# A hybrid streaming encoder trunk on eight cores: five output tiles moved to consecutive up pairs, weight requests moved earlier, two down tiles computed together, filler matmuls removed

### What does this kernel compute?

```python
def layer(x, pool_buf, conv_buf, ffn_buf, offset, w_in, pool_mix, ..., w_up, ffn_conv_w, w_down):
    h = rmsnorm(x, g_pre_mix)
    z = h @ w_in                                   # (T, 2048) = [v | B | C | u]
    ...
    pooled, new_pool = multiscale_pool(v, pool_buf, offset)      # trailing means over 2, 4, 8, 16
    ya = jnp.einsum('btgc,gcd->btgd', pooled..., pool_mix) * pool_scale
    conv_out, new_conv = causal_dwconv(gc * u, conv_buf, conv_w) # 3 taps
    yb = gb * conv_out
    mix = jnp.concatenate([head_rmsnorm(ya, 4, g_pool_out),
                           head_rmsnorm(yb, 8, g_conv_out)], axis=-1) @ w_out
    x = x + rmsnorm(mix, g_post_mix)
    h = rmsnorm(x, g_pre_ffn)
    up, new_ffn = causal_dwconv(h @ w_up, ffn_buf, ffn_conv_w)   # 1024 -> 2 x 2816, 3 taps
    f = (jax.nn.silu(up[..., :D_FF]) * up[..., D_FF:]) @ w_down  # 2816 -> 1024
    x = x + rmsnorm(f, g_post_ffn)
```

### What does the change do?

Output tiles 12 to 16 stand behind up pairs 1, 2, 3, 4 and 5, and the norms that follow them are moved with them. The output weights' slots are given back after pair 5 (`O_FREED`), and the doubled weight requests stand at pairs 6 to 9. The last two down tiles of block a, and those of block b in all layers but the last, are computed together by `down_two`, weight unit by weight unit, and the slot of each unit is given back when both tiles have read it. Their residuals and norms are moved into the next stage. Requests for weights are moved: eight in parts 20 to 23 of the z stage, and ten or eleven around the last two down tiles. At the start the filler matmuls and their memset are gone, and the order of squares, roots, turns, copies and weight requests for the first six input tiles is changed. Left out below are helper tables, the engine that copies a turned tile and the list of stores.

```diff
--- before.py
+++ after.py
@@ -149,7 +149,6 @@
 NPART = 24
 FIRST = 6
 TURNED = 8
-WARM = (24, 4, 5, 14)
 NU = 78
 
 
@@ -171,11 +170,11 @@
 
 MIX_STEPS = [(12, 13, 14, 15, 16, 17, 18, 19, 20, 21, 22, 23)] + [(10, 11, 12, 13, 14, 15, 16, 17, 19, 20, 22, 23)] * 3
 NMIX = 12
-UP_STEPS = {1: 12, 3: 13, 5: 14, 7: 15, 9: 16}
-O_FREED = 10
-UP_TWO = (12, 13, 14, 15, 16, 17, 18, 19)
-UP_POSTS = {0: (11,), 2: (12,), 4: (13,), 6: (14,), 8: (15,), 10: (16,)}
-UP_NORMS = {0: (10,), 1: (11,), 3: (12,), 5: (13,), 7: (14,), 9: (15,), 11: (16,)}
+UP_STEPS = {1: 12, 2: 13, 3: 14, 4: 15, 5: 16}
+O_FREED = 6
+UP_TWO = (6, 7, 8, 9)
+UP_POSTS = {0: (11,), 2: (12,), 3: (13,), 4: (14,), 5: (15,), 6: (16,)}
+UP_NORMS = {0: (10,), 1: (11,), 3: (12,), 4: (13,), 5: (14,), 6: (15,), 7: (16,)}
 
 
 def out_tile(l, p):
@@ -200,7 +199,7 @@
 def late_squares(l, p):
     if l == 0:
         return [("i", 0, t) for t in INIT_STEPS.get(p, ())]
-    return [(l - 1, "d", 15)] if p == 5 else []
+    return [(l - 1, "d", DB_TILES[p - 6])] if p in (4, 5) else []
 
 
 def late_norms(l, p):
...
@@ -565,10 +564,6 @@
                     m = pe.i.matmul(bank(2 * k + kt // 4, kt % 4 * 128, kt % 4 * 128 + p),
                                     src.ap(kt * 128, kt * 128 + 128, p), ident.ap(0, p, p), start=True, stop=True)
                 m.then_inc(T_MM.h, T_MM.up(u))
-
-            def spin(n):
-                for _ in range(n):
-                    pe.i.matmul(bank(0, 0, 368), ones128.ap(0, 128), sqp[1].ap(0, 368), start=True, stop=True)
 
             def z_product(l, p, m):
                 ci, j = PARTS[l][p]
@@ -663,6 +658,33 @@
                 if give_back:
                     release[q] = (O_MM, u)
 
+            def down_two(us, ks):
+
+                l = us[0][0]
+                blk, src, base = ("a", act_a, 0) if us[0][2] < 8 else ("b", act_b, HB)
+                for u, k in zip(us, ks):
+                    pairs_of[u] = k
+                    own(2 * k, D_POST, u)
+                    own(2 * k + 1, D_POST, u)
+                for ui in range(NPAIR // 2):
+                    q = unit_no(l, "d" + blk, ui)
+                    pe.wait_ge(W_IN[W_SLOT[q]], q)
+                    w = wslot[W_SLOT[q]]
+                    for u, k in zip(us, ks):
+                        a, p = tile_col(u[2])
+                        for kt in (2 * ui, 2 * ui + 1):
+                            pe.wait_ge(P_GATE, (l, blk, kt))
+                            for hf in range(2):
+                                c0 = kt % 2 * D + hf * 512
+                                m = pe.i.matmul(bank(2 * k + hf, 0, 512), src[kt].ap(a - base, a - base + p),
+                                                w.ap(c0, c0 + 512), start=kt == 0, stop=kt == NPAIR - 1)
+                        if ui == NPAIR // 2 - 1:
+                            m.then_inc(O_MM.h, O_MM.up(u))
+                            release[q] = (O_MM, u)
+                        elif u == us[1]:
+                            m.then_inc(D_UNIT.h, D_UNIT.up(q))
+                            release[q] = (D_UNIT, q)
+
             def last_product(u, k):
                 l, _, t = u
                 a, p = tile_col(t)
@@ -716,11 +738,9 @@
                 if t_:
                     release[q] = (U_MM, (l, "b", i, 1))
 
-            pe.wait_ge(D_INIT, "spin")
             for t in range(3):
-                spin(WARM[t])
                 turn(("i", 0, t), t + 1)
-            spin(WARM[3])
+            turn(("i", 0, 3), 2)
             for l in range(L):
                 for p in range(NPART):
                     z_product(l, p, 0)
@@ -729,16 +749,15 @@
                             turn(u, 3)
                     z_product(l, p, 1)
                     if l == 0 and p == 0:
-                        turn(("i", 0, 3), 2)
                         turn(("i", 0, 4), 3)
                     z_product(l, p, 2)
+                    if l == 0 and p == 0:
+                        turn(("i", 0, 5), 2)
                     if p >= 2:
                         mean_squares(l, p - 2)
                     z_product(l, p, 3)
                     if p:
                         pool_mix(l, p - 1)
-                    if l == 0 and p == 0:
-                        turn(("i", 0, 5), 2)
                     for u in out_tile(l, p):
                         out_product(u, 3)
                 mean_squares(l, NPART - 2)
@@ -751,17 +770,20 @@
                     for u in up_tiles({k: (t,) for k, t in UP_STEPS.items()}, l, i):
                         out_product(u, UP_PAIRS[turn_of % 4])
                         turn_of += 1
-                for t in DA_TILES:
-                    down_product((l, "d", t), UP_PAIRS[turn_of % 4], t == DA_TILES[-1])
+                for t in DA_TILES[:-2]:
+                    down_product((l, "d", t), UP_PAIRS[turn_of % 4], False)
                     turn_of += 1
+                down_two([(l, "d", t) for t in DA_TILES[-2:]], [UP_PAIRS[(turn_of + k) % 4] for k in range(2)])
                 for i in range(NPAIR):
                     up_product_b(l, i, 0)
                     up_product_b(l, i, 1)
-                for t, k in zip(DB_TILES, DB_PAIRS):
-                    if (l, "d", t) == LAST:
-                        last_product(LAST, k)
-                    else:
-                        down_product((l, "d", t), k, t == DB_TILES[-1])
+                for t, k in zip(DB_TILES[:-2], DB_PAIRS):
+                    down_product((l, "d", t), k, False)
+                if l + 1 < L:
+                    down_two([(l, "d", t) for t in DB_TILES[-2:]], DB_PAIRS[-2:])
+                else:
+                    down_product((l, "d", DB_TILES[-2]), DB_PAIRS[-2], False)
+                    last_product(LAST, DB_PAIRS[-1])
 
         ua_pair = {}
 
@@ -934,11 +956,12 @@
 
             act.wait_ge(D_INIT, 0)
             act.i.activation(out=b_cst[:, 195:196], in_=epsv.ap(0, 1), func=AF.Square)
-            for t in range(FIRST - 2):
+            for t in range(4):
                 squares_pre(("i", 0, t))
             turned_copy(("i", 0, 1), 2)
-            turned_copy(("i", 0, 2), 3)
             squares_pre(("i", 0, 4))
+            squares_pre(("i", 0, 5))
+            turned_copy(("i", 0, 3), 2)
             for l in range(L):
                 if l:
                     act.wait_ge(VEC_IN[1], 1)
...
@@ -986,19 +1007,23 @@
                     silu(l, "a", i)
                     if i == SAMPLE_PAIR:
                         sample_in((l, "o", 16))
-                for t in DA_TILES[:-1]:
+                for t in DA_TILES[:-2]:
                     squares_post((l, "d", t))
                     squares_pre((l, "d", t))
+                squares_post((l, "d", DA_TILES[-2]))
                 squares_post((l, "d", DA_TILES[-1]))
                 for i in range(NPAIR):
-                    up_taps_b(l, i, 0)
-                    if i == 0:
-                        squares_pre((l, "d", DA_TILES[-1]))
-                    up_taps_b(l, i, 1)
+                    for t_ in range(2):
+                        up_taps_b(l, i, t_)
+                        if i == 1:
+                            squares_pre((l, "d", DA_TILES[t_ - 2]))
                     silu(l, "b", i)
-                for t in DB_TILES[:-1]:
+                for t in DB_TILES[:-2]:
                     squares_post((l, "d", t))
                     squares_pre((l, "d", t))
+                squares_post((l, "d", DB_TILES[-2]))
+                if l == L - 1:
+                    squares_pre((l, "d", DB_TILES[-2]))
                 squares_post((l, "d", DB_TILES[-1]))
             last_squares_pre(LAST)
             last_scale(LAST)
@@ -1166,7 +1191,6 @@
                 m.then_inc(D_UTAP.h, D_UTAP.up((l, "b", i, t_, 1)))
 
             dve.i.memset(ones128.ap(0, 128), 1.0 / 128)
-            dve.i.memset(sqp[1].ap(0, 368), 0.0).then_inc(D_INIT.h, D_INIT.up("spin"))
             dve.i.memset(ident.ap(0, 128), 1.0).then_inc(D_INIT.h, D_INIT.up("id"))
             dve.i.memset(onesblk.ap(0, 128), 0.0).then_inc(D_INIT.h, D_INIT.up("blk"))
             dve.wait_ge(D_INIT, "blk")
@@ -1183,13 +1207,14 @@
             dve.i.memset(halfv.ap(0, 1), -0.5)
             dve.i.memset(epsv.ap(0, 1), EPS).then_inc(D_INIT.h, D_INIT.up(0))
             pre_norm(("i", 0, 0))
+            turned_copy(("i", 0, 0), 1)
             pre_norm(("i", 0, 1))
             pre_norm(("i", 0, 2))
-            turned_copy(("i", 0, 0), 1)
             pre_norm(("i", 0, 3))
+            turned_copy(("i", 0, 2), 3)
             pre_norm(("i", 0, 4))
-            turned_copy(("i", 0, 3), 2)
             pre_norm(("i", 0, 5))
+            turned_copy(("i", 0, 4), 3)
             v3 = b_vec[:, :].rearrange("p (l c) -> p l c", l=L)
             for l in range(L):
                 if l < 2:
@@ -1200,19 +1225,22 @@
                                         ALU.mult).then_inc(D_VEC.h, D_VEC.up(l))
                     dve.wait_ge(D_VEC, l)
                 for p in range(NPART):
```

(93 more changed lines are left out.)

### What does the profiler show before the change?

How to read it: one execution, slowest core, us unless ns; L and a number is a source line. 1 busy time by engine, 2 the same in 40 slices (tenths; PEclk the granted TensorE clock), 3 DMA queues, 4 the chain that set the end, 5 groups by cost and what they waited for, 6 DMA issues and landing times.

```text
span 2684.0 us, 44875 instructions; the slowest of 8 cores (2665.7 to 2684.0 us)
## 1 busy us (share of the span) xinstructions
PE 2638.0 (98%) x14419; PEld 1409.5 (53%) x14591; DVE 1856.2 (69%) x1991; ACT 1327.3 (49%) x2240; POOL 1214.9 (45%) x1773
## 2 busy tenths in 40 slices
PE   8999999999999989999999999999999999999998
PEld 5554445664655434566465544456546554445653
DVE  6988755774688856577468887457747888746764
ACT  5775433552567533355256754245426665424542
POOL 5874433442666433344266644234426754424431
PEclk9999999999999999999999999999999999999999
DMA  8779867744836996764483678486456476938432
GB/s 209 165 145 176 169 121 157 130 72 123 166 99 130 126 160 134 149 132 71 115 181 96 141 159 168 109 178 96 71 138 143 118 169 139 171 90 173 72 71 88
DMA packets 221366, 356.98 MB, mean 133 GB/s; under 512 B 141584, under 2 KB 142736, under 8 KB 221136
## 3 DMA queue, kind: packets, MB, share of 16 engines
q0 software_dynamic: 45504, 164.12, 37.6%
q1 hardware_dynamic: 175488, 189.71, 28.4%
q10 hardware_dynamic: 144, 0.26, 0.0%
HBM read 415.79 MB, written 69.84 MB: 181 GB/s over the span
## 4 chain that ended last, share of the span: by engine, by line
PE 89%; SPq 4%; DVE 2%; DMA 2%; issue 1%; POOL 1%; ACT 1%; DVEq 0%; POOLq 0%; ACTq 0%
PE psum_all L713 24%; PE psum_all L657 22%; PE psum_all L692 18%; PE psum_all L583 14%; PE psum_all L629 7%; SPq L1549 2%; DMA sb_sm<-sb_hs 1%; SPq L1530 1%; PE psum_all L653 1%; PE psum_all L604 0%; PE psum_all L606 0%; PE psum_all L596 0%; DVE sb_hs L1020 0%; PE psum_all L678 0%; DVE sb_r L1089 0%
## 5 line engine op out<-in xcount | busy, mean ns | idle before, releaser
L1410 POOL TENSOR_TENSOR sb_r<-sb_r 128x1024 bf16<-128x1024 f32 (+1 forms) x176 | 426.6, 2424 | 694.4 <-DVE sb_r L1165 389.0
L713 PE MATMUL psum_all<-sb_h,sb_w 128*128 128x366 bf16 x4224 | 656.5, 317 | 0.0
L692 PE MATMUL psum_all<-sb_h,sb_w 128*128 128x512 bf16 x2760 | 614.6, 381 | 15.9 <-DVE sb_r L1154 9.0
L657 PE MATMUL psum_all<-sb_w,sb_r 128*128 128x512 bf16 x2713 | 595.8, 379 | 3.5 <-issue 0.6
L713 PEld LDWEIGHTS psum_all<-sb_h,sb_w 128*128 128x128 bf16 x4224 | 408.6, 97 | 247.8
L583 PE MATMUL psum_all<-sb_h,sb_w 128*128 128x364 bf16 (+3 forms) x3072 | 489.2, 313 | 3.0 <-ACT sb_h L835 1.3
L692 PEld LDWEIGHTS psum_all<-sb_h,sb_w 128*128 128x128 bf16 x2816 | 275.7, 98 | 348.9 <-issue 22.9
L657 PEld LDWEIGHTS psum_all<-sb_w,sb_r 128*128 128x128 bf16 x2772 | 270.8, 98 | 327.4 <-issue 1.6
L583 PEld LDWEIGHTS psum_all<-sb_h,sb_w 128*128 128x128 bf16 x3072 | 298.9, 98 | 170.9 <-issue 8.5
L1161 DVE SCALAR_TENSOR_TENSOR sb_r<-psum_all,sb_vec,sb_r 128x1092 f32<-128x1092 f32 (+2 forms) x224 | 244.4, 1109 | 146.6 <-ACT sb_r L925 146.6
L1299 POOL TENSOR_TENSOR sb_ss<-sb_ss,sb_cst 128x1 f32<-128x1 f32 (+1 forms) x287 | 65.3, 228 | 570.8 <-ACT sb_tp L795 294.0
(11 more groups left out here) (99 smaller groups left out, 2274.3 us busy)
## 6 DMA issues: line engine op xcount, KB each, us to landing
sb_w<-wts POOLq DMA_DIRECT2D x312, 512.0 KB, 9.8
res<-sb_x SPq DMA_DIRECT2D x112, 512.0 KB, 4.2
sb_x<-res SPq DMA_DIRECT2D x112, 512.0 KB, 5.2
sb_x<-xp SPq DMA_DIRECT2D x32, 512.0 KB, 8.8
sb_g<-gains SPq DMA_DIRECT2D x16, 512.0 KB, 9.4
yp<-sb_x SPq DMA_DIRECT2D x15, 512.0 KB, 3.3
sb_h<-sb_hs SPq DMA_TRANSPOSE x120, 3.2
res<-sb_x SPq DMA_DIRECT2D x7, 256.0 KB, 5.0
```

What stands on the lines that cost most here:

```text
L657: m = pe.i.matmul(bank(2 * k + hf, 0, 512, p), src[kt].ap(a - base, a - base + p), w.ap(c0, c0 + 512), start=kt == 0, stop=kt == NPAIR - 1)
L692: m = pe.i.matmul(bank(ua_pair[l, i, t_] * 2 + c, 0, 512), w.ap(c0, c0 + 128), hv[kt].ap(512 * c, 512 * c + 512), start=kt == 0, stop=kt = ...
L713: m = pe.i.matmul(bank(k, 0, CB + 2), w.ap(c0, c0 + 128), hv[kt].ap(a - 2, a + CB), start=kt == 0, stop=kt == KT - 1)
L1410: pool.i.tensor_tensor(dst, b_r[:, g:g + n], b_r[:, v:v + n], ALU.mult).then_inc(P_GATE.h, P_GATE.up((l, blk, i)))
```

### How fast was the old version?

| | us |
|---|---|
| three timed runs | 2709.69, 2795.88, 2678.3 |
| median of them | 2709.69 |
| the profiled execution's own time | 2685.83 |
| its span, slowest core (core 2) | 2684.0 |
| span of the other seven cores | 2665.7 to 2668.8 |
| TensorE busy in the span | 2638.0 (98%) |
| TensorE weight load | 1409.5 (53%) |
| VectorE busy | 1856.2 (69%) |
| ScalarE busy | 1327.3 (49%) |
| GpSimd busy | 1214.9 (45%) |
| mean granted TensorE clock, core 2 | 0.995 |
| mean granted TensorE clock, other cores | 0.997 to 0.998 |

### What was predicted before the run?

TensorE's matmul stream was taken as the bound, busy 2638 of 2684 us. Small layer terms either way and the start summed to about +3 us on 2678 to 2710 us: likeliest 2692 us, 2670 to 2720 us 8 times in 10.

### What happened to the run time?

Run time went up by 1.7%.

| | before | changed |
|---|---|---|
| median of four runs, us | 2723.49 | 2740.48 |
| lowest, us | 2678.30 | 2724.41 |
| profiled execution, us | 2685.83 | 2724.41 |
| its slowest core, us | 2684.0 (core 2) | 2722.6 (core 1) |
| its fastest core, us | 2665.7 | 2672.9 |

The ratio of the changed kernel to the kernel before is 1.0166, with a 95% interval of 1.0115 to 1.0216: slower by 1.7%. The ratio and not the medians tells the effect, since some executions of any kernel here are disturbed (the cores of one die run at a lower clock) and only the ratio leaves these out.

A forecast was written before the change was run, and what follows sets the result against it.

The forecast's parts named there:

- add slack to weight transfers: Steady layer: output weights given back after pair 5, earlier requests and paired down tiles win 0 to 2 us per layer.
- a disturbance: One layer of one core took 674.1 us, 17.4 us more; judged not curable by the order of the work.
- The row of tiles: Up pairs 1 to 5, each with an output tile: VectorE's 9.2 us keeps up with TensorE's 10.4 us.
- The deferred norms: Norms of the two down tiles, moved to the next stage: a loss of 0 to 2 us per layer.
- The start: Kernel start without 47 fillers: slow projection matmuls cost 5 us, fewer early requests and earlier turning return perhaps 2 us.
- The prediction's strongest rival: Every layer: VectorE backlog at pair 0 and doubled tiles at stage ends stop TensorE some 14 us; slower over 2%: 0.03.

### Why was the prediction wrong?

The prediction said 2692 us, 2670 to 2720, and no change. The kernel became 1.7% slower (ratio 1.0166, interval 1.0115 to 1.0216), and its three lowest executions lay between 2724 and 2742 us, above the range.

**The main cause.** The weights are asked for earlier: eight units instead of four in the last parts of the z stage, and the rest of the catching up in four doubled requests right behind the output tiles, where it had been eight of them later on. They meet SyncE's transposes, stores and loads of token tiles on the same DMA engines. With this alone put into the kernel before (its four doubled requests behind its own last output tile), the ratio was 1.0226 (1.0168 to 1.0284). With this alone taken out of the changed kernel it was 0.9941 (0.9899 to 0.9983). The two runs show the cause from both sides. With only the doubled requests moved, from pairs 6 to 9 to pairs 14 to 17, the ratio was 1.0047 (1.0009 to 1.0084); putting back all the requests of the z stage and of block a took it to 0.9941. So the doubled requests of block a are a large part. The rest points to the z stage, whose requests were not moved alone. The same order shows in SyncE's queue: of the 1024 transposes of the 8 cores, 48 took over 5 us to issue in the kernel before and 148 with the earlier requests put in; in the changed kernel it was 139, and 35 with the requests put back.

**The step that failed** is the sentence that earlier requests "add slack to weight transfers", priced at 0 to 2 us for each layer and only on the good side. It looked at who receives the weights and not at who shares the way. TensorE lost almost nothing to late weights in the kernel before (one core of eight waited 3.4 us for them in block a), so there was next to no slack to buy; and the price was paid by others. On the slowest core the four layers took 6.5, 16.0, 20.6 and 6.6 us longer, from one beginning of block b to the next, than on the core that was stopped least. In the changed kernel a transpose at the seam of z stage and block a took 17.9 us to issue on the slowest core, core 1, where the one at the same place on core 1 had taken 1.25 us:

```profile
862.52 17.93 SPq L1586 DMA_TRANSPOSE sb_h<-sb_hs  x1
```

The packets of SyncE's transfers took 33.8% of the DMA engines' span, where the same packets and bytes had taken 28.4% (the slowest core of each kernel).

The Trainium skill says this on its page "DMA: Bandwidth & Descriptors", section "Issuing engines are not separate DMA queues": DMAs that ScalarE, SyncE or GpSimd start "will ultimately run on the same 16 DMA engines and interleave with each other". This case's traces agree: requests from GpSimd alone, put earlier, raised the slow issues of SyncE's transposes from 48 to 148. Why the packets take longer (a share of 1.24 for 152 GB/s over 100 us, against 0.79 for 153 GB/s), and why a transpose then holds SyncE, the runs do not show.

**How late transfers became lost time.** On the slowest core the sample tile was there, in its worst layer, 33.4 us after the issue of its transpose, and ScalarE's copy of that tile stands behind pair 15. ScalarE waited 26.0 us there, and the taps behind the copy with it; TensorE, which needs their banks, waited 18.9 us. On that core TensorE waited 44.3 us for taps in block a: 28.0 us where ScalarE had waited for the sample tile, in three layers, and 14.1 us where VectorE had waited for a residual row, whose load stood in SyncE's program behind a transpose that took 20.0 us to issue. The core took 49.7 us longer than the least stopped one, which had waited 3.1 us for such taps. What is left fits the clock: behind the stall of 14.1 us it was at the lower of its two levels (0.50 of full speed) for 3.4 us of matmuls before it was back at 1.00. With the copy moved behind pair 20 the late sample tile stopped hardly anything (one wait of 3.3 us in 32), and the two lowest executions were 2690.63 and 2693.62 us, the lower of them 34 us under the changed kernel's lowest. Two executions give no interval, so this share is an indication. The late residual rows were still there: VectorE waited 23.7 us for them on the worst two cores.

**What had been a hint.** The prediction saw that one layer of one core had taken 17.4 us more than the others and called it a disturbance that has nothing to do with the order of the work. It was the same mechanism, once in 32: ScalarE had waited 18.0 us for the sample tile in just that layer. The waits of that core, and three of SyncE's rows from that layer, with the requests still where they had been:

```profile
ACT sb_h L839 <- DMA sb_sm<-sb_hs: 18.0, 1, 18.0
PE psum_all L692 <- DVE sb_r L1154: 9.0, 2, 4.9
...
875.26 16.86 SPq L1549 DMA_TRANSPOSE sb_h<-sb_hs  x1
894.12 13.16 SPq L1549 DMA_TRANSPOSE sb_h<-sb_hs  x1
...
925.36 17.86 SPq L1549 DMA_TRANSPOSE sb_h<-sb_hs  x1
```

TensorE waited 9.0 us for taps and 3.4 us for weights in that layer; the rest of the 17.4 us fits the granted clock, a mean of 0.91 and 0.83 in the two 20 us around its waits. So slow issues are not made by the earlier requests alone. They occur without them, and the earlier requests made them three times as many. The kernel before already stood near an edge, and these waits showed which. With the requests of z stage and block a as before and all else changed, this wait was absent in all cores of the profiled execution, which fits the 0.6% that this kernel won; that it is the whole of the 0.6% was not tested.

**The row of tiles** was judged rightly. The prediction let VectorE keep up in the row, with 9.2 us of work for a pair with a tile against TensorE's 10.4 us. The runs agree: with the row alone in the kernel before the ratio was 0.9975 (0.9941 to 1.0009). And putting the tiles back in the changed kernel left it at 1.0132 (1.0059 to 1.0205).

**The pairs of down tiles and the deferred norms.** The deferred norms were priced at a loss of 0 to 2 us for each layer. A layer without a stop took 658.0 us instead of 656.7 us: 1.3 us more, inside that. With the requests put back it still took 657.8 us, so this part is not theirs. It was not separated further.

**The start** was sized wrongly, with the wrong sign. The prediction had the kernel lose 5 us by some 40 slow matmuls at 0.125 us each and win back 2 us by the new order, so lose 3 us. Sixteen were slow: 4.32 us in place of 2.55 us, so 1.8 us lost. But the kernel before, with its fillers, had a slow sixteen as well, 3.65 us in place of 2.55 us, behind a wait for a tile; against it only 0.7 us are lost. And the second part began at 29.4 us, 2 us earlier than the 31.4 of before. The fillers bought less than their removal was taken to cost.

**The prediction's strongest rival** had TensorE wait some 14 us in every layer, for about 2750 us in all, and it named VectorE's backlog and the doubled tiles as reasons. Loss of about that size came on the slowest core in two of four layers (16.0 and 20.6 us), but by another way. That its direction was right is luck and not insight.

### What carries over to other kernels?

Before a transfer is asked for earlier, look whether anybody waits for it; if nobody does, there is nothing to win, and here the request took room from transfers that share its engines. The queue is the place to see that: here an issue took 1.2 us when it ran freely and ten us or more when it did not, at the same bytes and packet counts. Where an engine works in order, put a wait for something that is not needed soon as late as it can stand, because it stops everything behind it; and read a single slow layer on a single core as the first sign of a cliff until its waits have been looked at.

### What did the runs show of the hardware?

Packets took longer at the same rate: over 100 us of the second layer the packets' share rose from 0.79 to 1.24 at 153 and 152 GB/s, and within it a stretch of 20 us had 79 GB/s at 1.24 where it had been 206 at 0.97. What changed ahead of it was the density of weight requests, not the bytes of the kernel.

SyncE is held up while it issues. A transpose took 1.2 us to issue at its fastest and up to 24 us in the changed kernel, and stores of residual rows took up to 20 us; what stands behind in SyncE's program is issued only after that. This happened in every kernel, for 35 to 48 of 1024 transposes with the requests late and for 139 and 148 with them early.

All cores ran the same program, and the same crowding stopped one core in three layers and another in none. The kernel's time is that of the slowest of eight, so a wait that comes in 11 of 32 places, now on one core and now on another, is likely to be paid each time: the three lowest executions of the changed kernel took 2724 us and more, though each had a core of 2673 us or less.
